# Router and first gather reordered: turned raw rows, split of the last tile before its norm factor, one gather for two experts

## What was changed

- The raw rows of `h` are turned, not the normed ones; `g_ffn` is multiplied into the router weights once, and the norm factor is applied to the logits. Turns and logits move: tile 0's logits stand before the product of tile 1's second half, and two sets of turns stand inside products.
- The parts for the gather are made without GpSimd: VectorE makes the rests and the low parts, ScalarE casts the other two. The last tile (1) is split raw, in halves, before its norm factor is known. The first gather takes these raw parts; a product of the selection with the factor's own bf16 parts gives a factor for each slot, which is multiplied into the gathered inputs with `g_ffn`. Tile 1 is split again, normed, for all later experts.
- Experts 0 and 1 are gathered together in two halves, each of four feature blocks by 128 slots. All their selections are made by one VectorE instruction.
- 2.5 MB of expert 8's down rows are loaded during the mixer, in place of after the `w_out` product and after the router.

```diff
...
-    jobs += [(n, "v") for n in ("out2", "out00", "ht2a", "ht2b", "out01", "logits2", "out10", "ht0a", "ht0b", "out11",
-                                "logits0", "ht1a", "ht1b", "logits1", "rank")]
+    jobs += [(n, "v") for n in ("out2", "out00", "ht2a", "ht2b", "out01", "logits2", "ht0a", "ht0b", "out10", "logits0",
+                                "ht1a", "out11", "ht1b", "logits1", "rank")]
...
                 for k in range(2):
-                    sp.dma_start(early_down[k], w_down[EARLY, k // KQ, :, k % KQ * D:(k % KQ + 1) * D]).then_inc(s_early, 16)
+                    load_early(k)
+                sp.wait_ge(s_st, N_ST)
+                load_early(3)
                 load_gu(0, 2)
+                sp.wait_ge(filled, JOB["gb7"] + 1)
+                sp.wait_ge(s_hs, 1)
+                for h in range(2):
+                    sp.dma_start(spare[:, h * HALF:(h + 1) * HALF],
+                                 w_down[EARLY, 1, :, h * HALF:(h + 1) * HALF]).then_inc(s_early, 16)
                 load_gu(0, 3)
...
-                sp.wait_ge(s_split, 3 * TILES)
-                for h in range(2):
-                    sp.dma_start(spare[:, h * HALF:(h + 1) * HALF],
-                                 w_down[EARLY, 1, :, h * HALF:(h + 1) * HALF]).then_inc(s_early, 16)
...
-                def rest(n, i):
-                    pool.wait_ge(filled, JOB[f"ht{i}b"] + 1)
-                    for s in range(2):
-                        pool.wait_ge(s_split, 3 * n + s + 1)
-                        rows = P if i < 2 else (2 - s) * T_S
-                        part = h_split[:, s, i, :] if i < 2 else h_rows[0:rows, :]
-                        h = h_tok[0:rows, i, :]
-                        pool.tensor_tensor(h, h, part, ALU.subtract).then_inc(s_rest, 1)
-                pool.wait_ge(s_m, NT)
-                for n, i in enumerate(TILE_ORDER):
-                    rest(n, i)
...
+                def h_part(n, i, s):
+                    rows = P if i < 2 else (3 - s) * T_S
+                    part = h_split[:, s, i, :] if i < 2 else h_rows[0:rows, :]
+                    if s == 0:
+                        act.wait_ge(s_hn, n + 1)
+                        ins = act.activation(part, acc[0:rows, i, :], ACT.Copy, scale=stat[0:rows, 21 + i:22 + i])
+                    else:
+                        act.wait_ge(s_rest, n + 1)
+                        ins = act.copy(part, h_rest[0:rows, :])
+                    ins.then_inc(s_split, 1)
+                for n, i in enumerate((2, 0)):
+                    if i == 2:
+                        act.wait_ge(s_rep, 1)
+                    else:
+                        act.wait_ge(empt_v, EV("out01"))
+                    square(i, y_e, 12)
                     root(i, TILES + n + 1, 15)
-                    act.wait_ge(s_hn, n + 1)
-                    for s in range(3):
-                        if s:
-                            act.wait_ge(s_rest, 2 * n + s)
-                        rows = P if i < 2 else (3 - s) * T_S
-                        part = h_split[:, s, i, :] if i < 2 else h_rows[0:rows, :]
-                        act.copy(part, h_tok[0:rows, i, :]).then_inc(s_split, 1)
+                    for s in range(2):
+                        h_part(n, i, s)
...
+                def square_half(c, at):
+                    return act.activation(y_e[:, half(c)], acc[:, 1, half(c)], ACT.Square, accum_out=stat[:, at:at + 1])
+                def raw_high(c):
+                    act.copy(h_split[:, 0, 1, half(c)], acc[:, 1, half(c)]).then_inc(s_raw, 1)
+                def raw_mid(c):
+                    act.wait_ge(s_rawr, c + 1)
+                    act.copy(h_split[:, 1, 1, half(c)], h_rest[:, half(c)]).then_inc(s_raw, 1)
+                act.wait_ge(empt_v, EV("out10"))
+                square_half(0, 9)
+                raw_high(0)
+                raw_mid(0)
+                act.wait_ge(empt_v, EV("out11"))
+                raw_high(1)
+                square_half(1, 13).then_inc(s_sq, 1)
+                act.wait_ge(s_ms, 2 * TILES)
+                act.activation(stat[:, 19:20], stat[:, 16:17], ACT.Sqrt, scale=1.0 / D).then_inc(s_root, 1)
+                raw_mid(1)
+                act.wait_ge(s_hn, TILES)
+                act.activation(inv_b[:, 0, :], ones_h[:], ACT.Copy, scale=stat[:, 22:23]).then_inc(s_invb, 1)
+                act.wait_ge(s_invb, 1)
+                act.activation(inv_r, inv_b[:, 0, :], ACT.Identity, bias=stat[:, 22:23], scale=-1.0).then_inc(s_invb, 1)
+                act.wait_ge(s_invb, 2)
+                act.copy(inv_b[:, 1, :], inv_r).then_inc(s_invb, 1)
+                act.wait_ge(s_invb, 3)
+                act.activation(inv_b[:, 2, :], inv_b[:, 1, :], ACT.Identity, bias=inv_r[:, 0:1], scale=-1.0).then_inc(s_invb, 1)
...
+                act.wait_ge(s_xg, 2)
+                for s in range(2):
+                    h_part(2, 1, s)
...
+                def turn_h(i, h, ready):
+                    pe.wait_ge(*ready)
+                    z = fill(f"ht{i}{'ab'[h]}")
+                    for k in range(4):
+                        ins = turn(z[:, k * P:(k + 1) * P], acc[:, i, cols(4 * h + k)])
+                    ins.then_inc(filled, 1)
+                def logits_half(i, h, z):
+                    pe.wait_ge(empt_v, EV(f"ht{i}{'ab'[h]}"))
+                    for k in range(4 * h, 4 * h + 4):
                         ins = nc.tensor.matmul(z[:, 0:E], h_cm[:, k, i * P:(i + 1) * P], w_rt[:, k, :],
                                                start=(k == 0), stop=(k == NT - 1))
+                    return ins
+                def logits(i):
+                    z = fill(f"logits{i}")
+                    for h in range(2):
+                        ins = logits_half(i, h, z)
                     ins.then_inc(filled, 1)
...
                 out_rows(0, (0,))
-                turn_h(2)
-                out_rows(0, (1,))
+                for h in range(2):
+                    fill(f"ht2{'ab'[h]}")
+                z = fill("out01")
+                for k in range(NT):
+                    if k == NT // 2:
+                        for h in range(2):
+                            turn_h(2, h, (s_rep, 1))
+                    ins = nc.tensor.matmul(z[:, :], mt[:, k, 0:P], w_out_cols(k, 1), start=(k == 0), stop=(k == NT - 1))
+                ins.then_inc(filled, 1)
                 logits(2)
+                for h in range(2):
+                    turn_h(0, h, (empt_v, EV(f"out0{h}")))
                 out_rows(1, (0,))
-                turn_h(0)
-                out_rows(1, (1,))
                 logits(0)
-                turn_h(1)
-                logits(1)
+                fill("ht1a")
+                z = fill("out11")
+                for k in range(NT):
+                    if k == NT // 2:
+                        turn_h(1, 0, (empt_v, EV("out10")))
+                    ins = nc.tensor.matmul(z[:, :], mt[:, k, P:2 * P], w_out_cols(k, 1), start=(k == 0), stop=(k == NT - 1))
+                ins.then_inc(filled, 1)
+                fill("ht1b")
+                z = fill("logits1")
+                logits_half(1, 0, z)
+                turn_h(1, 1, (empt_v, EV("out11")))
+                logits_half(1, 1, z).then_inc(filled, 1)
                 z = fill("rank")
                 pe.wait_ge(s_mask, TILES)
                 for i in range(TILES + 1):
                     for j in range(min(i + 1, TILES)):
-                        before = ones_h if j < i else tri
-                        ins = nc.tensor.matmul(z[:, i * E:(i + 1) * E], before[:], mask_h[:, j, :],
+                        rows = P if j < 2 else T_S
+                        m = ones_h if j < i else (tri if j < 2 else tri_s)
+                        ins = nc.tensor.matmul(z[:, i * E:(i + 1) * E], m[0:rows, :], mask_h[0:rows, j, :],
                                                start=(j == 0), stop=(j == min(i, TILES - 1)))
                 ins.then_inc(filled, 1)
+                def slot_factors(z):
+                    for s in range(3):
+                        nc.tensor.matmul(z, inv_b[:, s, :], sel[:, 1].rearrange("p b s -> p (b s)"), start=(s == 0), stop=False)
+                    nc.tensor.matmul(z, ones_h[:], sel[:, 0].rearrange("p b s -> p (b s)"), start=False, stop=False)
+                    nc.tensor.matmul(z, ones_h[0:T_S, :], sel[0:T_S, 2].rearrange("p b s -> p (b s)"),
+                                     start=False, stop=True).then_inc(s_fac, 1)
+                def gather_half(bk, half):
+                    for n in range(4):
+                        t = 4 * half + n
+                        z = ps[:, bk, n * 2 * CAP:(n + 1) * 2 * CAP]
+                        for s in range(3):
+                            for i in range(2):
+                                nc.tensor.matmul(z, h_split[:, s, i, cols(t)], sel[:, i].rearrange("p b s -> p (b s)"),
+                                                 start=(s == 0 and i == 0), stop=False)
```

(240 more changed lines are left out.)

10 lines of the change are left out of this document (removed).

## What the kernel has to compute

```python
h = x + m @ w_out
xf = rmsnorm(h, g_ffn)
logits = xf @ w_router + b_router
vals, idx = lax.top_k(logits, TOP_K)          # 4 of 32
probs = jax.nn.softmax(vals, axis=-1)
combine = jnp.einsum('nk,nke->ne', probs, jax.nn.one_hot(idx, N_EXPERTS))
for e in range(N_EXPERTS):
    g = jnp.minimum(xf @ w_gate[e] + b_gate[e], SWIGLU_LIMIT)
    u = jnp.clip(xf @ w_up[e] + b_up[e], -SWIGLU_LIMIT, SWIGLU_LIMIT)
    hdn = (u + 1.0) * (g * jax.nn.sigmoid(SWIGLU_ALPHA * g))
    out = out + combine[:, e:e + 1] * (hdn @ w_down[e] + b_down[e])
y = h + out                                    # then rmsnorm(y, g_final)
```

## Where the time went without the edit

| what | before |
|---|---|
| median of 3 runs | 1193.72 us (1193.26 to 1194.2) |
| profiled execution, its own time | 1193.32 us |
| its span in the profile | 1191.5 us |
| TensorE busy (matmul) | 1108.9 us, 93% |
| VectorE / ScalarE / GpSimd busy | 425.9 / 166.4 / 90.6 us |
| HBM read | 438.24 MB, 370 GB/s over the span |
| share of DMA engines, 200 to 215 us | 0.00 to 0.01 |
| share of DMA engines, 235 to 240 us | 0.00 |
| share of DMA engines, 290 to 295 and 295 to 300 us | 0.94 and 0.98 |
| share and rate of DMA engines, 500 to 1191 us | 0.99, 418 GB/s |
| chain that ended last | PE 70%, DMA 27% |

### One profiled run, no edit

How to read it: one execution, slowest core, us unless ns; L and a number is a source line. 1 busy time by engine, 2 the same in 40 slices (tenths; PEclk the granted TensorE clock), 3 DMA queues, 4 the chain that set the end, 5 groups by cost and what they waited for, 6 DMA issues and landing times.

```text
span 1191.5 us, 15234 instructions
## 1 busy us (share of the span) xinstructions
PE 1108.9 (93%) x5769; PEld 507.9 (43%) x5770; DVE 425.9 (36%) x1012; ACT 166.4 (14%) x329; POOL 90.6 (8%) x124
## 2 busy tenths in 40 slices
PE   7999999989999989899999899999999999999896
PEld 5777777553433323233433233323232333233323
DVE  4899999342231313131222222222212121212123
ACT  3211155230101010000000000000000000010103
POOL 3665110130000000000000000000000000000000
PEclk8999999989999999999999999999999999999999
DMA  9983432569999999999999999999999999999995
GB/s 284 313 270 137 155 113 99 213 212 387 426 428 427 427 428 426 429 427 428 429 426 429 430 426 429 430 427 429 429 430 427 429 430 427 429 430 426 428 427 188
DMA packets 59297, 440.38 MB, mean 370 GB/s; under 512 B 4982, under 2 KB 27766, under 8 KB 34794
## 3 DMA queue, kind: packets, MB, share of 16 engines
q1 hardware_dynamic: 58042, 436.94, 89.4%
q0 software_dynamic: 1024, 2.77, 0.8%
q10 hardware_dynamic: 192, 0.14, 0.0%
HBM read 438.24 MB, written 2.43 MB: 370 GB/s over the span
## 4 chain that ended last, share of the span: by engine, by line
PE 70%; DMA 27%; DVE 1%; ACT 1%; issue 0%; SPq 0%; DVEq 0%
PE ps L1150 26%; DMA ring<-in_w_gate 24%; PE ps L942 13%; PE ps L1210 11%; PE ps L1240 4%; PE ps L1129 4%; PE ps L1030 3%; PE ps L1053 2%; DMA ring<-in_w_down 2%; PE ps L910 2%; PE ps L1142 1%; PE ps L1244 1%; PE ps L1020 1%; PE ps L1335 1%; PE ps L1131 1%; PE ps L1203 1%
## 5 line engine op out<-in xcount | busy, mean ns | idle before, releaser
L1150 PE MATMUL ps<-ring,ws 128*64 128x512 f32 x2032 | 459.2, 596 | 41.5 <-DMA ring<-in_w_up 25.2
L1150 PEld LDWEIGHTS ps<-ring,ws 128*64 128x64 f32 x2032 | 139.1, 137 | 329.6 <-issue 245.7
L1210 PE MATMUL ps<-ring,ws 128*64 128x512 f32 x960 | 216.9, 595 | 7.4 <-DMA ring<-in_w_down 7.2
L942 PE MATMUL ps<-ws,ring 128*128 128x288 f32 x640 | 158.8, 411 | 0.0
L942 PEld LDWEIGHTS ps<-ws,ring 128*128 128x128 f32 x640 | 122.9, 192 | 34.3
L1210 PEld LDWEIGHTS ps<-ring,ws 128*64 128x64 f32 x960 | 65.6, 137 | 126.2 <-issue 105.2
L1713 DVE TENSOR_TENSOR acc<-ps,acc 128x1024 f32<-128x1024 f32 x30 | 36.7, 1225 | 192.6 <-PE ps L1240 192.6
L1690 DVE TENSOR_SCALAR ws<-ps 128x512 f32<-128x512 f32 x32 | 22.1, 691 | 197.1 <-PE ps L1150 197.1
L1509 DVE SCALAR_TENSOR_TENSOR ps<-ws,par,ps 128x256 f32<-128x256 f32 x232 | 91.8, 481 | 0.2 <-DVE ps L1509 0.2
L1695 DVE TENSOR_SCALAR ws<-ps 128x512 f32<-128x512 f32 x32 | 22.1, 691 | 158.8 <-PE ps L1150 158.8
L814 ACT COPY ws<-ps 64x512 f32<-64x512 f32 x62 | 35.9, 579 | 258.5 <-PE ps L1210 258.1
(11 more groups left out here) (228 smaller groups left out, 691.8 us busy)
## 6 DMA issues: line engine op xcount, KB each, us to landing
ring<-in_w_up SPq DMA_DIRECT2D x64, 2048.0 KB, 25.0
ring<-in_w_gate SPq DMA_DIRECT2D x63, 2048.0 KB, 24.9
ring<-in_w_down SPq DMA_DIRECT2D x60, 2048.0 KB, 23.7
ring<-in_w_in SPq DMA_DIRECT2D x20, 1024.0 KB, 13.2
ring<-in_w_conf_pw SPq DMA_DIRECT2D x4, 1024.0 KB, 6.2
ring<-in_w_out SPq DMA_DIRECT2D x4, 1024.0 KB, 6.2
ring<-in_w_down SPq DMA_DIRECT2D x4, 1024.0 KB, 22.7
ws<-in_w_gate SPq DMA_DIRECT2D x2, 1024.0 KB, 16.6
```

What stands on the lines that cost most here:

```text
L942: ins = nc.tensor.matmul(z[:, 0:T], w[:, k, i * P:(i + 1) * P], hn[:, k, :], start=(k == 0), stop=(k == NT - 1))
L1150: ins = nc.tensor.matmul(ps[h * CAP:(h + 1) * CAP, bk + q // 2, :], x_e[:, KQ * (q % 2) + t, b, :], w[:, t, h * 512:(h + 1) * 512], start= ...
L1210: ins = nc.tensor.matmul(ps[h * CAP:(h + 1) * CAP, bk, :], hid_t[:, b, k % KQ, k // KQ, :], w[:, h * 512:(h + 1) * 512], start=False, stop ...
```

## A guess before measuring

The start of the saturated weight stream, set by the first expert chunk's use, bounds the kernel: 2.7 to 4.2 us earlier plus some 0.4 us of gaps, sum 3.9 us, gives 1189.8 us, between 1187.4 and 1191.8.

## Timing with the edit

Run time stayed within half a per cent, down by 0.33%.

The changed kernel takes 1190.07 us (median of 7 runs) against 1193.76 us of the kernel before in the same comparison: a ratio of 0.9967, 95% interval [0.9956, 0.9977], so it is faster by 0.33%. One of the seven took 1653.42 us at a mean granted clock of 0.653 and is left out of the ratio; the other six lie between 1189.58 and 1190.95 us. The profiled execution took 1190.95 us by its own time, with a span of 1189.2 us against 1191.5.

The account below looks back on a forecast made before the run.

Parts of the forecast that it names:

- The kernel ends earlier by just as much as the first use comes earlier, plus small gaps.: Weight stream, saturated from 275 us: ring is full, next load leaves after first expert chunk's use, so that start sets the end.
- The first use comes 2.7 to 4.2 us earlier.: Router to first expert chunk: gather ready at 260.8, chunk at 264.1, or 265.6 at low clock, against 268.34 before.
- Some 0.4 us of gaps near 290 us.: Weight stream near 290 us: the second gather falls away, removing some 0.4 us of gaps (shares 0.94 and 0.98).
- The total of 3.9 us: Whole kernel: first use 2.7 to 4.2 us earlier plus some 0.4 us of gaps, sum 3.9 us, giving 1189.8 us.
- 2.5 MB of early down rows move between two stretches with free bandwidth.: Early down-row loads: the 2.5 MB move from one stretch with free bandwidth into another.
- The strongest way to a slower kernel: First expert chunk: clock not back before it, 3.5 us more, gain eaten, 1194 us; chance of slower 0.03.

## Review

### Why the prediction was right in its total and wrong in its parts

**What the measured outcome comes from.** The kernel's end is set by the stream of expert weights, which runs at about 428 GB/s from some 275 us until near 1160 us and whose next loads leave when TensorE frees the ring's slots. The changed kernel is 3.7 us faster (1193.76 to 1190.07 us, ratio 0.9967, interval [0.9956, 0.9977]) for two reasons, both in that start: the gather of expert 1, 2.8 us of TensorE between expert 0's third chunk and expert 1's first, is gone, which is worth 1.6 us; and the first use of a slot comes earlier, by 0.7 us in the profiled execution and by an estimated 2 us in the median one. The first reason is shown by putting the gather's work back. The second is read from the two traces, in which the gather begins 2.8 us earlier (261.56 against 264.34); no run undoes the reordering of the router by itself, so what each part of it brings stays open. The six profiled executions put the two apart (times in us; the last column is the difference of the two before it):

| kernel | first load behind a used chunk | fourth | span | span less first |
|---|---|---|---|---|
| before | 272.04 | 285.39 | 1191.5 | 919.5 |
| changed | 271.36 | 282.10 | 1189.2 | 917.8 |
| changed, early down rows loaded late again | 269.92 | 280.65 | 1187.7 | 917.8 |
| changed, 3.25 us of gather products after the third chunk | 271.45 | 285.55 | 1190.8 | 919.4 |
| changed, the same products ahead of the first chunk | 273.75 | 284.48 | 1191.6 | 917.9 |
| changed, identity products in TensorE's waits | 268.53 | 279.26 | 1186.3 | 917.8 |

Where nothing stands between the chunks, the span is the time of the first load plus 917.8 us, within 0.1 us, whether that load leaves at 268.5 or at 273.8. With about 3 us of other products between the third and the fourth chunk it is that plus 1.6 us, in the kernel before and in the experiment alike, and the medians say the same (1191.69 against 1190.07).

**"The kernel ends earlier by just as much as the first use comes earlier, plus small gaps."** Right, and shown: with 3.25 us of products ahead of the first chunk the kernel took 3.3 us more, and in four executions the end followed the first load within 0.1 us.

**"The first use comes 2.7 to 4.2 us earlier."** This term was mis-sized: it was 0.68 us in the profiled execution. The sum let the last `w_out` product end at 254.3 us and the gather begin at 260.8; they came at 253.8 and 261.6, so the steps between took 7.8 us and not 6.5. The larger fault lies in the gather. At the upper clock its eight groups take 3.1 us, and the prediction let the clock be low for half of them. It was low for seven of the eight, at 0.75 us each, so that from the gather's start to the first chunk 6.3 us went by, not 3.3 to 4.8:

```profile
254.00:256.00 2.00, 1.28 (x10) 1.01 (x9) 1.16 (x3) 1.24 (x3) 0.00 (x0) 1.00 0.78 147
256.00:258.00 2.00, 1.44 (x8) 1.30 (x8) 1.16 (x6) 1.41 (x4) 0.20 (x1) 0.65 0.91 385
258.00:260.00 2.00, 0.73 (x9) 0.54 (x9) 1.57 (x9) 1.92 (x4) 0.38 (x1) 0.50 1.00 426
...
264.00:266.00 2.00, 2.00 (x22) 2.00 (x20) 0.69 (x1) 0.00 (x0) 0.00 (x0) 0.50 0.01 4
266.00:268.00 2.00, 2.00 (x22) 1.59 (x21) 0.63 (x1) 0.63 (x1) 0.00 (x0) 0.79 0.00 0
```

These are stretches of 2 us of the changed kernel (length; busy time of TensorE, weight loads, VectorE, ScalarE, GpSimd; granted clock; DMA share; GB/s). The clock goes to 0.50, the lower of its two levels (1.2 GHz of 2.4), at 256.6 us, in the second half of the last logits: TensorE had waited 0.8 us ahead of them, and they took 1.45 us where the same products took 1.09 in the kernel with the early rows loaded late. It returns at 266.9 us, at the end of the last group but one.

The kernel before ran this part at the lower clock too, from 257.4 to 267.6 us, but each of its eight groups held 64 slots and not 128:

```profile
264.34 0.48 PE ps L1113 x6
...
267.11 0.32 PE ps L1113 x6
267.60 0.70 DVE ws L1667
```

Its gather took 3.3 us, that of the changed kernel 5.8. So the gather of two experts at the lower clock took back 2.5 of the 2.8 us by which it began earlier.

That the lower clock was the cost was shown by filling the waits with 23 identity products: the clock stayed at 1.00, each group took 0.39 us, the first load left at 268.53 us and the kernel took 1188.07 us. So the lower clock cost the profiled execution 2.8 us, 0.3 of them ahead of the gather. The Trainium skill, "Advanced Engine Details and Errata", section "Clock Domains", says that the array's clock is gated to 1.2 GHz when it is idle. The trace agrees in the level; the fall itself came when TensorE was busy again, half a microsecond behind its wait.

**"Some 0.4 us of gaps near 290 us."** Mis-sized too, in the other direction. The shares of the DMA engines of the kernel before (0.94 and 0.98) hardly show the gap; the rates do: 370 and 400 GB/s in stretches of 5 us against 441 and 433 after the change, which is 0.52 MB or 1.2 us at 428 GB/s. The experiment that puts the gather's time back measured 1.6 us. The likely reason is the ring, by an argument that no run tests by itself. Expert 1's first chunk frees the fourth slot, and the next chunk is read from a buffer apart and frees none, so the fifth load leaves 6.9 us behind the fourth: at 292.3 us in the kernel before, at 289.0 after the change. An estimate from these times: four loads of 2 MB take 19.6 us at 428 GB/s, so those that begin at 272.04 us last until 291.6, less than the 292.3 at which the fifth leaves, while after the change they last until 291.0 and the fifth is there at 289.0. This gives 0.6 us of the kernel before's 1.6, and 1.4 in the experiment, so it isn't the whole account.

**The total of 3.9 us was met by luck.** In the profiled executions 0.7 + 1.6 = 2.3 us, which is the difference of the spans (1191.5 and 1189.2), while the medians differ by 3.7 us. The changed kernel's profiled execution took 1190.95 us, 0.9 more than its median, and that of the kernel before 1193.32 us, 0.4 less than its own. An estimate for the medians: the execution of 1190.07 us had a span of 1188.3 us, and less the 917.8 us of the table that puts its first load at 270.5 us; the kernel before with 1193.76 us had a span of about 1192.0, and less 919.5 that gives 272.5. So the first use came about 2.0 us earlier in the median, still less than the 2.7 to 4.2 us that were forecast, and the missing gap gave 1.6. The forecast had 3.5 (the middle of its range) and 0.4, and these two errors nearly cancel. That the clock explains the executions without a trace is an inference: with the early rows loaded late it returned at 264.2 us and not at 266.9, and the first load left 1.4 us sooner.

**"2.5 MB of early down rows move between two stretches with free bandwidth."** Right: loaded late again, the kernel took 1190.65 us, ratio to before 0.9974 [0.9964, 0.9984], 0.6 us above the changed kernel, where 5.9 us more was the price if they had been on the path. They now leave an empty stretch (share 0.00 between 265 and 270 us) in which the queue waits for the first used chunk.

**The strongest way to a slower kernel** was that the clock would not return before the first expert chunk, which would then take 3.5 us more. It nearly came about in the profiled execution: the clock returned 1.0 us before that chunk.

### What to carry to other kernels

When a kernel ends with a saturated stream through a ring of buffers, count a change by the times at which the slots are freed, each one and not the first alone: ahead of the first, each microsecond counts in full; between later ones, by what the queue has left. Bytes moved out of a stretch in which the queue then waits for a slot gain little or nothing (moving them back cost 0.6 us here, which isn't clear of the intervals). When a chain of short steps ahead of the start is cut down, TensorE's remaining work there may run at the lower clock, so cost it at both levels, or fill the waits with products that nobody reads.

### What the hardware showed that was not expected

- The moments at which the clock falls and returns are not fixed by the instruction stream. In four kernels with the same products on TensorE up to there, and a gather that began at 261.2 to 261.6 us, it fell at 256.6, 256.7, 257.4 and 258.0 us and returned at 266.9, 267.0, 264.2 and 264.8 us, in this order: where it fell later, it returned sooner. That alone moves the first load by up to 1.5 us.
- The clock fell although TensorE had been busy for 1.28 of the 2 us between 254 and 256 us and was busy again from 256.06 us on; 23 products of some 0.13 us each, placed in three waits, were enough to keep it up.
- A busy share of the DMA engines of 0.94 stood beside a rate of 370 GB/s, where 1.00 stood beside 429: the rate shows a gap of the stream better than the share.
